# Attention scores with the keys on the partitions, a first pass for the row maximum, V projected ahead, O kept transposed

### Which function is being tuned?

```python
z = h @ w_in                                        # 384 + 256 + 32 columns
q_lat, kv_lat = rms_norm(z[:, :384]), rms_norm(z[:, 384:640])
q = (q_lat @ w_uq).reshape(S, 16, 64 + 32)          # last 32 get the rotary turn
kv = (kv_lat @ w_ukv).reshape(S, 16, 64 + 64)       # k_nope, v
s = (q_nope @ k_nope.T + rope(q_rope) @ rope(k_rope).T) * 96 ** -0.5
p = softmax(where(key_pos <= q_pos, s, -inf), axis=-1)
y = (p @ v).reshape(S, 1024) @ w_o
```

### What does the change do?

- Scores are computed as K times Q, with 128 keys on the partitions and up to 512 queries in the free dimension, in 12 chunks a head (four in the first half of the queries, eight in the second). The exponential of a chunk is then itself an operand of the product with V.
- The maximum of a row has to be known before. A first pass (`rough`) multiplies the rounded parts alone, queries on the partitions, one head ahead; VectorE reduces it, a matmul turns the negated maxima into a row, ScalarE writes it into row 96 of the rounded Q, and a row of ones in K adds it to the scores.
- V of all heads is projected before the first head (16 groups of six matmuls) and kept; K is projected for two heads at a time, transposed at once. Both are now made of rounded parts.
- V has a 65th column of ones, so row 64 of the product is the row sum. O stays with its dimensions on the partitions. The sums go through DMA onto 128 partitions, are inverted on VectorE, are stored to DRAM, and are read back spread over 64 partitions; VectorE then multiplies.
- The transposes of the probabilities, of K and of O fall away, and so do VectorE's copies of turned probabilities and the small products and scalings per block.
- The load of w_o moves from ahead of the heads to the last two heads. In the expert stage the signal that a down weight has landed is given ahead of the wait that precedes the next gate and up load, and not behind that load.

The core of the diff (most removed lines are left out; the listing above has them):

```diff
+            def spread(h, half):
+                sp.wait_ge(un_out, h * 2 + (half + 1))
+                sp.dma_start(sums[:, half, :], o_un[VH:VH + 1, half, :].rearrange("o (p c) -> o p c", c=4)).then_inc(ld_sum, 16)
+                sp.wait_ge(inv_done, h * 2 + (half + 1))
+                sp.dma_start(inv_rows[half].rearrange("(p c) -> p c", c=4), inv[:, half, :]).then_inc(inv_stored, 16)
+                sp.wait_ge(inv_stored, h * 32 + (half * 16 + 16))
+                sp.dma_start(inv_bc[0:VH, half, :], inv_rows[half:half + 1, :].broadcast_to([VH, 512])).then_inc(ld_bc, 16)
+            def head(h, first, odd_next, wq_left, wk_left, pair):
+                if wq_left:
+                    sp.wait_ge(wq_rest, h + 2)
+                    load_wq(h * QH + 2 * QH)
+                if odd_next and wk_left:
+                    sp.wait_ge(wk_rest, pair + 1)
+                    load_wk(pair + 1)
+                if not first:
+                    spread(h - 1, 1)
+                spread(h, 0)
...
+            sp.wait_ge(vh_out, H)
             sp.dma_start(wo_sb, w_o[0].rearrange("(k p) n -> p k n", p=P)).then_inc(ld_wo, 16)
...
+                sp.wait_ge(ld_dn[(e - 3) % SLOTS], 16 * ((e - 3) // SLOTS + 1))
+                sp.sem_inc(dn_ready, 1)
                 split_all = sp.value_load(end_i[0:1, 0, e - SLOTS:e - SLOTS + 1], min_val=2, max_val=2 * TILES_MAX)
                 sp.wait_ge(gu_lo, split_all)
                 load_gate_up(e)
-                sp.wait_ge(ld_dn[(e - 3) % SLOTS], 16 * ((e - 3) // SLOTS + 1))
-                sp.sem_inc(dn_ready, 1)
...
+            def k_proj(half, bank):
+                cols = slice(half * 512, (half + 1) * 512)
+                for k in range(2):
+                    ins = mm_parts(PS[:, bank, :], wk_hi[:, k, :], wk_lo[:, k, :], kvlat_hi[:, k, cols], kvlat_lo[:, k, cols],
+                                   k == 0, k == 1)
+                ins.then_inc(kp_done, 1)
...
+            def v_proj(g):
...
+                for k in range(2):
+                    ins = mm_parts(PS[:, v_bank(g), :], kvlat_hi[:, k, t * P:(t + 1) * P], kvlat_lo[:, k, t * P:(t + 1) * P],
+                                   wv_hi[:, k, half * 512:(half + 1) * 512], wv_lo[:, k, half * 512:(half + 1) * 512],
+                                   k == 0, k == 1)
+                ins.then_inc(v_done, 1)
...
+            def rough(n, np_, i, fresh):
+                if i == 0:
+                    pe.wait_ge(q_split, n * 2 + 1)
+                    pe.wait_ge(k_out, n * 2 + 1)
+                    pe.wait_ge(lo_out, n * 2 + 1)
+                elif i == 1:
+                    pe.wait_ge(k_out, n * 2 + 2)
+                    pe.wait_ge(lo_out, n * 2 + 2)
                 else:
+                    pe.wait_ge(max_done, n * T + (i - 1 if i < 4 else i))
+                if fresh is not None and i < 2:
+                    pe.wait_ge(k_kept, fresh * 2 + (i + 1))
+                if i == 4:
+                    pe.wait_ge(q_split, n * 2 + 2)
+                w = (i + 1) * P
+                for lo in range(0, w, 512):
+                    hi = min(w, lo + 512)
+                    bank = i % 2 if i < 4 else lo // 512
+                    mm(PS[:, bank, 0:hi - lo], qT_hi[np_][0:QH, i * P:(i + 1) * P], kT_hi[np_][0:QH, lo:hi], True, hi < w)
+                    if hi == w:
+                        ins = mm(PS[:, bank, hi - lo - P:hi - lo], ident_bf[:], causal_bf[:], False, True)
+                ins.then_inc(mx_done, 1)
+            def turn_max(n, i):
+                pe.wait_ge(max_done, n * T + (i + 1))
+                if i == 0 and not (isinstance(n, int) and n == 0):
+                    pe.wait_ge(row_out, n * 2)
+                if i == 4:
+                    pe.wait_ge(row_out, n * 2 + 1)
+                ins = mm(PS[0:1, 5, (i % 4) * P:(i % 4 + 1) * P], nm[:, i:i + 1], ident_r[:], True, True)
+                if i % 4 == 3:
+                    ins.then_inc(mt_done, 1)
+            def scores(h, hp, c):
+                half, j, q0, w, diag = chunk(c)
+                if not (isinstance(h, int) and h == 0 and c < 3):
+                    pe.wait_ge(exp_done, h * CHUNKS + (c - 2))
+                if c == 0:
+                    pe.wait_ge(k_out, h * 2 + 2)
                     pe.wait_ge(lo_out, h * 2 + 2)
+                if c in (0, 4):
+                    pe.wait_ge(q_rest, h * 2 + (1 + half))
+                    pe.wait_ge(row_out, h * 2 + (1 + half))
+                at = PS[:, 2 + c % 3, 0:w]
+                ks, qs = slice(j * P, (j + 1) * P), slice(q0, q0 + w)
+                mm(at, kT_hi[hp][0:QH + 1, ks], qT_hi[hp][0:QH + 1, qs], True, False)
+                mm(at, kT_hi[hp][0:QH, ks], qT_lo[hp][0:QH, qs], False, False)
+                ins = mm(at, kT_lo[hp][0:QH, ks], qT_hi[hp][0:QH, qs], False, not diag)
+                if diag:
+                    ins = mm(PS[:, 2 + c % 3, 0:P], causal_bf[:], ident_bf[:], False, True)
                 ins.then_inc(s_done, 1)
+            def values(h, hp, c):
+                half, j, q0, w, diag = chunk(c)
+                pe.wait_ge(exp_done, h * CHUNKS + (c + 1))
+                if c == 0:
+                    pe.wait_ge(vh_out, h + 1)
+                if c in (0, 4) and not (isinstance(h, int) and h == 0):
+                    pe.wait_ge(un_out, h * 2 - (1 - half))
+                mm(PS[0:VH + 1, 6 + half, q0 - half * 512:q0 - half * 512 + w], v_h[hp][:, j, :], probs[c % 4][:, 0:w],
+                   j == 0, c in (3, CHUNKS - 1)).then_inc(pv_done, 1)
...
+            def head(h, hp, first, nxt, pair):
+                n, np_ = h + 1, 1 - hp
+                for c in range(CHUNKS):
+                    scores(h, hp, c)
+                    if c == 0:
+                        turn_max(h, T - 1)
+                    if nxt and c < 2:
+                        if c == 0:
+                            pe.wait_ge(max_done, n * T)
+                            pe.wait_ge(wq_rest, n + 1)
+                        q_proj(n, c, c)
+                    if pair is not None and 2 <= c < 4:
+                        pe.wait_ge(q_turned, n * 2 + (c - 1))
+                        if c == 2:
+                            pe.wait_ge(wk_rest, pair + 1)
+                        k_proj(c - 2, c - 2)
+                    if nxt and c >= 4:
+                        if c >= 5:
+                            turn_max(n, c - 5)
+                        rough(n, np_, c - 4, pair)
+                    if not nxt and 2 <= c < 10:
+                        mod_row(c - 2)
+                    if c >= 2:
+                        values(h, hp, c - 2)
                     elif not first:
+                        values(h - 1, np_, CHUNKS - 2 + c)
...
+            for g in range(16):
+                v_proj(g)
+                if g in (4, 5, 7, 8, 10, 11, 13, 14):
+                    if i >= 1:
+                        if i == 1:
+                            pe.wait_ge(idr_out, 1)
+                            pe.wait_ge(q_turned, 2)
+                        turn_max(0, i - 1)
+                    else:
+                        pe.wait_ge(krT_out, 2)
+                    rough(0, 0, i, 0)
+                    i += 1
+            pe.wait_ge(vA_out, 8)
...
+            def row_copy(h, hp, half):
+                act.wait_ge(mt_done, h * 2 + (half + 1))
+                nc.scalar.activation(qT_hi[hp][QH:QH + 1, half * 512:(half + 1) * 512], PS[0:1, 5, :], ACT.Copy).then_inc(row_out, 1)
+            def v_head(n, np_):
+                nc.scalar.activation(v_h[np_][:, :, 0:VH], V_all[:, :, bass.ds(n, 1), :].rearrange("p t o d -> p t (o d)"),
+                                     ACT.Copy).then_inc(vh_out, 1)
+            def o_copy(h, half):
+                act.wait_ge(pv_done, h * CHUNKS + (4 if half == 0 else CHUNKS))
+                if not (isinstance(h, int) and h == 0):
+                    act.wait_ge(on_out, h * 2 - (1 - half))
+                nc.scalar.activation(o_un[0:VH + 1, half, :], PS[0:VH + 1, 6 + half, :], ACT.Copy).then_inc(un_out, 1)
+            def probabilities(h, c):
+                half, j, q0, w, diag = chunk(c)
+                act.wait_ge(s_done, h * CHUNKS + (c + 1))
+                if not (isinstance(h, int) and h == 0 and c < 4):
+                    act.wait_ge(pv_done, h * CHUNKS + (c - 3))
+                nc.scalar.activation(probs[c % 4][:, 0:w], PS[:, 2 + c % 3, 0:w], ACT.Exp).then_inc(exp_done, 1)
+            def head(h, hp, first, nxt, pair, wq_left, wk_left, pair_next):
+                n, np_ = h + 1, 1 - hp
+                for c in range(CHUNKS):
+                    probabilities(h, c)
+                    if c == 1:
+                        row_copy(h, hp, 1)
+                    if nxt:
+                        if c in (2, 3):
+                            if np_ == 1:
+                                k_hi_odd(h, c - 2)
+                            elif c == 3:
+                                k_hi_even(n, pair, 0, 0)
```

(228 more changed lines are left out.)

387 lines of the change are left out of this document (155 added, 232 removed).

### What does the profiler show before the change?

One profiled execution on the slowest core, in us unless ns is written; L12 is line 12 of the kernel. 1 busy time (PEld: TensorE's weight loads), 2 busy tenths in 40 slices (PEclk: granted clock), 3 DMA queues, 4 the chain that ended last, 5 costly groups with the idle time before them and its releaser, 6 DMA issues.

```text
span 1190.4 us, 19114 instructions
## 1 busy us (share of the span) xinstructions
PE 1085.2 (91%) x6094; PEld 869.0 (73%) x6095; DVE 783.7 (66%) x1307; ACT 443.8 (37%) x762; POOL 284.1 (24%) x271
## 2 busy tenths in 40 slices
PE   0999799999999999999999993799999999999971
PEld 0755699999999999899688882667777777777630
DVE  8287355656566666666657778367777777777638
ACT  0432533333333334334411111345555555555402
POOL 1000211111111111111523331233333333333327
PEclk9999899999999999999999995599999999999986
DMA  9977200000000000000022226368889895698573
GB/s 349 329 275 261 100 13 8 7 7 7 7 7 7 7 7 7 7 7 17 19 71 72 72 75 279 131 244 329 342 313 360 336 343 194 252 341 316 188 285 151
DMA packets 62037, 182.72 MB, mean 153 GB/s; under 512 B 33586, under 2 KB 33586, under 8 KB 46386
## 3 DMA queue, kind: packets, MB, share of 16 engines
q1 hardware_dynamic: 51348, 165.50, 37.9%
q0 software_dynamic: 10656, 16.80, 4.1%
HBM read 177.02 MB, written 27.26 MB: 172 GB/s over the span
## 4 chain that ended last, share of the span: by engine, by line
PE 87%; DVE 8%; DMA 2%; issue 1%; ACT 1%; DVEq 0%; SPq 0%; POOLq 0%; ACTq 0%
PE banks L532 75%; PE banks L661 5%; PE banks L823 3%; PE banks L630 1%; DVE reg_mod L1103 1%; PE banks L840 1%; DMA reg_up<-in_w_mod_dram 1%; PE banks L763 1%; PE banks L542 1%; PE banks L689 1%; DMA reg_mod<-in_b_mod_dram 1%; DVE reg_x L1497 0%; DVE reg_up L1492 0%; DVE bn L1493 0%; PE banks L574 0%
## 5 line engine op out<-in xcount | busy, mean ns | idle before, releaser
L1438 DVE TENSOR_TENSOR wgu_lo<-gu_ring,wgu_hi 128x2048 fp32r<-128x2048 f32 x72 | 164.6, 2287 | 97.2 <-ACT wgu_hi L1042 95.5
L1042 ACT ACTIVATE wgu_hi<-gu_ring 128x2048 fp32r x72 | 137.7, 1914 | 159.1 <-PE banks L532 135.0
L532 PE MATMUL banks<-reg_work 128*128 128x64 f32 (+1 forms) x1216 | 158.6, 279 | 8.6 <-DVE reg_work L1403 7.5
L532 PEld LDWEIGHTS banks<-reg_work 128*128 128x128 f32 x1216 | 152.6, 199 | 12.1 <-DVE reg_work L1403 8.0
L946 ACT ACTIVATE reg_work<-banks,neg_max 128x128 f32<-128x128 f32 (+7 forms) x128 | 94.8, 741 | 178.5 <-DVE neg_max L1168 169.9
L1178 DVE COPY reg_work<-banks 128x512 f32<-128x512 f32 (+1 forms) x192 | 100.0, 547 | 53.9 <-PE banks L661 53.7
L532 PE MATMUL banks<-reg_x,reg_work 128*128 x288 | 129.7, 593 | 1.7 <-DVE reg_work L1449 1.7
L532 PE MATMUL banks<-wgu_hi,xgT_hi 128*128 128x512 f32 x288 | 117.8, 409 | 4.7 <-DVE xgT_lo L1428 4.7
L1168 DVE TENSOR_REDUCE neg_max<-banks 128x1 f32<-128x128 f32 (+7 forms) x128 | 96.9, 757 | 34.9 <-PE banks L532 32.3
L532 PE MATMUL banks<-wgu_hi,xgT_lo 128*128 128x512 f32 x288 | 114.6, 398 | 0.0
L532 PE MATMUL banks<-wgu_lo,xgT_hi 128*128 128x512 f32 x288 | 113.8, 395 | 0.0
(11 more groups left out here) (275 smaller groups left out, 2024.2 us busy)
## 6 DMA issues: line engine op xcount, KB each, us to landing
gu_ring<-in_w_gate_dram SPq DMA_DIRECT2D x32, 1024.0 KB, 6.2
gu_ring<-in_w_up_dram SPq DMA_DIRECT2D x32, 1024.0 KB, 9.0
reg_x<-in_w_down_dram SPq DMA_DIRECT2D x32, 1024.0 KB, 9.9
reg_up<-in_w_mod_dram SPq DMA_DIRECT2D x16, 1024.0 KB, 7.5
reg_x<-in_x_dram SPq DMA_DIRECT2D x2, 2048.0 KB, 14.5
reg_klo<-in_w_mod_dram SPq DMA_DIRECT2D x4, 1024.0 KB, 7.0
reg_work<-in_w_mod_dram SPq DMA_DIRECT2D x4, 1024.0 KB, 6.8
reg_x<-in_w_o_dram SPq DMA_DIRECT2D x1, 4096.0 KB, 17.2
```

Of the source, the lines that this page charges most:

```text
L532: return nc.tensor.matmul(o, a, b, start=start, stop=stop, skip_group_check=True)
L1042: nc.scalar.activation(wgu_hi[half][:], raw[:, :, half * 4:half * 4 + 4, :], ACT.Copy).then_inc(gu_hi, 1)
L1438: dve_.tensor_tensor(wgu_lo[half][:], raw[:, :, half * 4:half * 4 + 4, :], wgu_hi[half][:].bitcast(F32), ALU.subtract).then_inc(gu_lo, 1)
```

### What were the times without the change?

| | |
|---|---|
| median of 3 runs | 1189.37 us (1186.42 to 1189.67) |
| the profiled execution | 1192.19 us, span 1190.4 us |
| TensorE matmul / weight load busy | 1085.2 us (91%) / 869.0 us (73%) |
| VectorE / ScalarE / GpSimd busy | 783.7 / 443.8 / 284.1 us |
| chain that ended last | TensorE 87%, VectorE 8%, DMA 2% |
| heads (143 to 597 us of the span) | TensorE busy 449.16 us, VectorE 278.75, ScalarE 179.02, GpSimd 71.47 |
| O projection and first norm (602 to 720 us) | TensorE busy 112.55 us |
| experts (790 us to the end) | TensorE busy 366.76 us, DMA share 0.77 |

### Did it help?

Run time went up by 1.9%.

The changed kernel takes 1211.38 us (1209.8 to 1213.33, 4 runs) beside 1188.87 us for the kernel before on the same chip: ratio 1.0191, 95% interval 1.0178 to 1.0204. It is 1.9% slower. The changed kernel's profiled execution has a span of 1209.1 us.

The account below looks back on a forecast made before the run. TensorE, with no idle time in the head stage, was taken to set it by its instruction stream. Terms: -48 + 22 + 5 + 7 + 6 - 8 = -16, perhaps 3 more; 1170 us expected, 1142 to 1204 in 8 cases of 10.

Parts of the forecast that it names:

- V ahead: Before the heads: projecting V of all heads, 96 records, costs 22 us, and splitting its weights about 5 us.
- The instruction stream of a head: TensorE in the heads: 16.2 us removed, 13.2 us added per head, a gain of 3.0, 48 over 16 heads.
- The value products in plain float32: TensorE in each head: 4,608 columns, like nine pairs of 512-column records, near 0.44 us a record, 8.0 us added.
- Waits within the heads: Inside the heads: the serial first pass and row maximum cost some 0.4 us a head, 6 us in all.
- The end of the heads: Before O is projected: three transfers of the last sums, at least 2.1 us each, and later weights cost about 7 us.
- The way to the other side: In the heads: in-order VectorE and ScalarE waits lose 2.5 us a head rather than 0.4, giving about 1204 us.
- the spread of the inverse sums: In the heads: a wait for it holds back row maxima and exponentials; one possible source of 2.5 us a head.
- Q by way of GpSimd: In the heads: waiting for Q turned this way holds back row maxima and exponentials; possible source of 2.5 us a head.
- The chance of 0.17: Whole kernel: the probability given to a result slower by over 0.3%, beside 0.78 for faster by over 0.3%.
- Behind the heads: The 118 us after the heads: 56 transposes of O (6 us) and a few switches go, 8 us gained.
- the expert stage's earlier signal: Expert stage: signalling earlier that the down weights are there may give 3 us more.

### Why the forecast of a faster kernel was wrong

The measured outcome, 1211.4 us where 1170 was forecast, has one main cause: TensorE's work in the heads shrank as forecast, by 51.6 us of busy time, but in the new arrangement it has to wait for small steps of other engines and queues, and its idle time in the heads grew by 48.6 us. The heads as a whole gained 3 us, and nothing was left to pay for V ahead of them, which delays the first scores by 28 us. The largest of the waits is an order and no cost of the method: with one ScalarE copy moved one chunk earlier the kernel took 1190.4 us, and with the load of w_o, the weights of the projection behind the heads, also on another queue and behind the sums 1177.7 us, 0.9% under the kernel before (1188.8 us). Of the 41 us between the forecast and the measurement these two moves give back 33.7.

- **The instruction stream of a head: right.** It was priced at a gain of 3.0 us on the 28.1 us of a head. Two heads of the changed kernel take 54.74 us with 4.54 us of TensorE waits between them, 25.1 us of work a head. The value products in plain float32, forecast at 0.44 us a record, take about 0.43 us.
- **Waits within the heads: the step that failed.** The prediction put them at 0.4 us a head, 6 us in all. The trace shows 33.1 us: 19.2 for ScalarE's copy of the row of maxima (1.28 us in each of 15 heads), 8.5 for row maxima from VectorE, 5.4 for the rounded Q. The first was there to be read from the diff: ScalarE's list has the copy behind the exponential of chunk 9, TensorE's has the product that needs the copied bank behind the scores of chunk 9. Moving the copy alone brought 21.0 us.
- **The end of the heads: mis-sized.** It was put at 7 us, for the last row sums and the later load of w_o. Waits of 20.8 us came. The last sums alone cost 7.0 us before the first product with w_o. The load of w_o cost 13.8 us in head 14, not as data that came late but as 4 MB ahead of 2 KB of row sums that VectorE, and behind it TensorE, waited for. With that load on another queue at the same moment the kernel took 1207.7 us; with the sums, and the norm vectors ahead of them, also issued before it, 1196.8. The half clock after each of the two long waits comes on top.
- **The way to the other side was named, and it came by another wait.** The prediction said that VectorE and ScalarE take their work in order, and that a wait for the spread of the inverse sums or for Q by way of GpSimd might cost 2.5 us a head and end at 1204 us. The size was about right, 2.2 us a head, and that this agrees is luck: the largest part was the ScalarE copy, and the spread cost nothing between 180 and 560 us (VectorE waits for no transfer there). What it described, VectorE held by a transfer of the sums with row maxima behind it, came once, as the 13.8 us of head 14. The chance of 0.17 for a slower kernel was too small for a wait that the diff shows.
- **V ahead: about right.** 27 us were forecast for projecting V of all heads first and splitting its weights, and the first scores come 28 us later. It is no pure loss: leaving out two of its three products, 14.6 us of TensorE's work, saved only 6.8 us, since V covers the setup of the first head.
- **Behind the heads: mis-sized.** 8 us were forecast from dropping the transposes of O, and 2 came. The first products with w_o run at half clock from 627 to 632.5 us, some 12 of them 0.43 us apart and not 0.23, which takes 2.4 us; the rest stays open. The 3 us forecast for the expert stage's earlier signal are not there: with the signal put back alone the kernel took 1210.3 us, level with 1211.4.

### What carries over to other kernels?

Where one engine has no idle time, pricing its instruction stream tells what a rewrite can gain, and only the orders of the other engines tell what it will gain: for every wait in the new stream, write down what stands ahead of the awaited instruction in its own engine's list, and whether any of that needs the waiting engine's latest work. An engine that is busy 42% of the time can still hold up a full one if its list puts a half-microsecond copy behind the wrong exponential. A small transfer that something waits for should be issued before a large one: here that brought 10.9 us, where another queue alone brought 3.7.

### What did the runs show of the hardware?

- A 2 KB transfer between partitions lands 14.2 us after its issue behind 4 MB and 1 MB on the same queue, and 9.3 us after it with the 4 MB on another engine's queue and the 1 MB still ahead; the median of such transfers is 2.5 us. A 2 KB store with only the 4 MB in flight, on the other queue, lands after 5.3 us, beside a median of 1.4 us. The Trainium skill, DMA: Bandwidth & Descriptors, section "Issuing engines are not separate DMA queues", says that transfers started by different engines run on the same 16 DMA engines and interleave there. The trace agrees: a second queue does not clear the way (5.3 us beside 1.4), and the 2 KB of sums land 5.9 us before the 4 MB.
- VectorE's subtraction for the low part of K (64x512) takes 0.68 us when one operand lies in PSUM, for even heads. With both in SBUF, for odd heads, its median is 1.65 us, beside GpSimd work. Once, for head 1, a subtraction with both in SBUF started 0.05 us ahead of GpSimd's addition (32x512): it took 0.68 us, and the addition 1.78 us and not 1.28 as when VectorE is idle beside it. So the place of the operands alone does not make it slow. The Trainium skill, SBUF — State Buffer, section "SBUF: two separate sides", calls the port pair that VectorE and GpSimd share an exclusive lock, taken by whichever starts first, which also holds for VectorE operations with two SBUF inputs against GpSimd operations that read SBUF; the trace agrees in these numbers. No run removed the overlap, so what it costs the kernel is not shown.
- After TensorE waits of 13.8 and 7.0 us the products start 0.43 us apart for some 5 us, at a granted clock of 0.50, and then 0.23 us apart at 0.99 to 1.00: 1.2 GHz against 2.4.
